# Eight of 31 convolution taps on ScalarE and GpSimd beside VectorE's 23

### What is the reference?

```python
def conv_mixers(h, w_in, conv_a, conv_b, conv_b_bias, ln_g, ln_b, w_out):
    p = h @ w_in
    g_b, g_c, u_a, v_b, gate_b = jnp.split(
        p, [A_WIDTH, 2 * A_WIDTH, 3 * A_WIDTH, 3 * A_WIDTH + B_WIDTH], axis=-1)
    y_a = g_b * dwconv(g_c * u_a, conv_a)      # 3 taps
    u = v_b * jax.nn.sigmoid(gate_b)
    u = dwconv(u, conv_b) + conv_b_bias        # 31 taps
    y_b = jax.nn.silu(layernorm(u, ln_g, ln_b))
    return jnp.concatenate([y_a, y_b], axis=-1) @ w_out
```

### Which lines change?

ScalarE copies the padded u of a round from PSUM to SBUF. It multiplies the copy by eight taps: three products behind the short part's centre tap, five behind the cast of ya_hi and ahead of the side job's next steps. GpSimd adds the products in one running sum. Product 0 is the sum's start; the others alternate between two slots. GpSimd's adds stand in its queue between the weight subtractions. VectorE starts at the ninth tap when the copy is made, takes 10 taps ahead of the short part instead of 12, and adds GpSimd's sum at the end.

```diff
+    SIDE_TAPS = 8
+    def side_sum(t):
+        return upad[:, (t + 1) % 4, 0:CW]
+    def side_product(t, j):
+        return upad[:, (t + 2 + j % 2) % 4, 0:CW] if j else side_sum(t)
...
     # ScalarE, long_gate
+            act.wait_ge(*gated["u", t])
+            if t:
+                act.wait_ge(*tapped["conv_b", t - 1])
+            S.copy(upad[:, t, :], u_padded).then_inc(*evacuated.tick(("u", t)))
             steps(mod_work, 2)
+        def side_products(t):
+            for j in range(SIDE_TAPS):
+                if j == 0:
+                    act.wait_ge(*evacuated["u", t])
+                if j > 2:
+                    act.wait_ge(*pooled["conv_b", t, j - 2])
+                S.activation(side_product(t, j), upad[:, t, j:j + CW], ACT.Copy, scale=param("conv_b", j * 4 + t)
+                             ).then_inc(*side_made.tick((t, j)))
+                yield
         def short_mixer(t):
+            side = side_products(t)
...
                          scale=param("conv_a", 4 + t)).then_inc(*centred.tick(("conv_a", t)))
+            steps(side, 3)
             steps(mod_work, 2)
             casts("in_ab", t)
             act.wait_ge(*gated["ya", t])
             S.copy(ya_hi[:, t, :], ps(("in_ab", t), 2)[:, 0:TALL]).then_inc(*hi_made.tick(("ya", t)))
+            for _ in side:
+                pass
             steps(mod_work, 2)
...
     # VectorE, long_convolution
-            V.tensor_scalar(conv[:, t, :], u_padded[:, 0:CW], param("conv_b", t), param("conv_b_bias", t),
+            dve.wait_ge(*evacuated["u", t])
+            V.tensor_scalar(conv[:, t, :], u_padded[:, SIDE_TAPS:SIDE_TAPS + CW], param("conv_b", SIDE_TAPS * 4 + t),
...
-            for j in range(1, 31):
+            for j in range(SIDE_TAPS + 1, 31):
...
+            dve.wait_ge(*tapped["conv_b", t, 30])
+            dve.wait_ge(*pooled["conv_b", t, SIDE_TAPS - 1])
+            V.tensor_tensor(conv[:, t, :], conv[:, t, :], side_sum(t), ALU.add).then_inc(*tapped.tick(("conv_b", t)))
...
-                steps(taps, 12)
+                steps(taps, 10)
...
     # GpSimd
+        side = None
+        def side_adds(t):
+            for j in range(1, SIDE_TAPS):
+                pool.wait_ge(*side_made[t, j])
+                if j > 1:
+                    pool.wait_ge(*pooled["conv_b", t, j - 1])
+                G.tensor_tensor(side_sum(t), side_sum(t), side_product(t, j), ALU.add
+                                ).then_inc(*pooled.tick(("conv_b", t, j)))
+                yield
         for i in range(len(pieces)):
...
             G.tensor_tensor(w_lo[q][:, 0:size], raw[i % NRAW][:, 0:size], f32(w_hi[q][:, 0:size]), ALU.subtract
                             ).then_inc(*weight_lo.tick(i))
+            name, idx = pieces[i]
+            if name == "in_ab" and idx < 4:
+                side = side_adds(idx)
+                steps(side, SIDE_TAPS if idx == 3 else 2)
+            elif name == "in_ab" and idx >= 12 and side:
+                steps(side, 2 if idx < 16 else SIDE_TAPS)
```

More of the change, by code:

```diff
@@ L370, in build @@
     stuck, scanned, squeezed = signal("stuck"), signal("scanned"), signal("squeezed")
-    weight_hi = signal("weight_hi")
+    weight_hi, side_made = signal("weight_hi"), signal("side_taps_made")
     hi_made, evacuated, activated = signal("hi_made"), signal("evacuated"), signal("activated")
@@ L381, in build @@
     softened, copied, combined = signal("softened"), signal("copied"), signal("combined")
-    weight_lo = signal("weight_lo")
+    weight_lo, pooled = signal("weight_lo"), signal("added_by_gpsimd")
     banks = Banks(known, signals)
@@ L1902, in long_convolution @@
         def long_convolution(t):
-            V.tensor_scalar(conv[:, t, :], u_padded[:, 0:CW], param("conv_b", t), param("conv_b_bias", t),
-                            ALU.mult, ALU.add).then_inc(*tapped.tick(("conv_b", t, 0)))
+            dve.wait_ge(*evacuated["u", t])
+            V.tensor_scalar(conv[:, t, :], u_padded[:, SIDE_TAPS:SIDE_TAPS + CW], param("conv_b", SIDE_TAPS * 4 + t),
+                            param("conv_b_bias", t), ALU.mult, ALU.add).then_inc(*tapped.tick(("conv_b", t, SIDE_TAPS)))
             yield
-            for j in range(1, 31):
+            for j in range(SIDE_TAPS + 1, 31):
                 dve.wait_ge(*tapped["conv_b", t, j - 1])
@@ L1909, in long_convolution @@
                                        conv[:, t, :], ALU.mult, ALU.add
-                                       ).then_inc(*tapped.tick(("conv_b", t, j), *([("conv_b", t)] if j == 30 else [])))
+                                       ).then_inc(*tapped.tick(("conv_b", t, j)))
                 yield
+            dve.wait_ge(*tapped["conv_b", t, 30])
+            dve.wait_ge(*pooled["conv_b", t, SIDE_TAPS - 1])
+            V.tensor_tensor(conv[:, t, :], conv[:, t, :], side_sum(t), ALU.add).then_inc(*tapped.tick(("conv_b", t)))
         def long_gate(t):
```

### What does the profiler show before the change?

The page is one execution under the profiler, slowest core; times in us unless marked ns, Lnnn a source line. Parts: engine busy times, 40 slices in busy tenths (PEclk is TensorE's granted clock), DMA queues, the critical chain, the costliest instruction groups (busy, mean ns, idle before and its releaser), DMA issues.

```text
span 3047.9 us, 33582 instructions
## 1 busy us (share of the span) xinstructions
PE 2766.6 (91%) x13796; PEld 2209.1 (72%) x13796; DVE 1171.8 (38%) x2007; ACT 1016.9 (33%) x1585; POOL 832.6 (27%) x359
## 2 busy tenths in 40 slices
PE   3998899999999988999999799977789899799996
PEld 2776678888888865578888677866655588688885
DVE  3567343313223346443223325324445421341423
ACT  2111332213212326443333346422344332343422
POOL 0221132222222220044444332310110144244442
PEclk6999899999999999999999899877779999899998
DMA  5333123323221210023232321111100022222221
GB/s 202 126 126 118 42 77 124 104 90 119 90 94 53 75 62 1 17 81 104 90 104 80 106 70 51 65 63 50 45 25 21 28 97 100 90 97 97 97 95 64
DMA packets 72281, 247.04 MB, mean 81 GB/s; under 512 B 8128, under 2 KB 8640, under 8 KB 72128
## 3 DMA queue, kind: packets, MB, share of 16 engines
q1 hardware_dynamic: 53424, 186.83, 17.9%
q10 hardware_dynamic: 18704, 58.05, 5.4%
HBM read 240.66 MB, written 4.19 MB: 80 GB/s over the span
## 4 chain that ended last, share of the span: by engine, by line
PE 83%; DVE 9%; ACT 4%; DMA 1%; issue 1%; POOL 0%; ACTq 0%; DVEq 0%
PE psum L566 21%; PE psum L567 20%; PE psum L568 20%; PE psum L697 2%; PE psum L645 1%; DVE conv L1908 1%; PE psum L780 1%; PE psum L596 1%; PE psum L598 1%; PE psum L597 1%; PE psum L800 1%; DVE scratch L1787 1%; PE psum L1055 1%; PE psum L790 1%; PE psum L609 1%
## 5 line engine op out<-in xcount | busy, mean ns | idle before, releaser
L2406 POOL TENSOR_TENSOR w_lo<-w_raw,w_hi 128x1024 fp32r<-128x1024 f32 (+2 forms) x355 | 832.4, 2349 | 2182.6 <-ACT w_hi L1106 2182.5
L566 PE MATMUL psum<-h_hi,w_hi 128*128 128x512 f32 (+1 forms) x2128 | 799.0, 375 | 3.4 <-DVE psum L1921 3.4
L567 PE MATMUL psum<-h_lo,w_hi 128*128 128x512 f32 (+1 forms) x2128 | 786.2, 369 | 0.0
L568 PE MATMUL psum<-h_hi,w_lo 128*128 128x512 f32 (+1 forms) x2128 | 785.3, 369 | 0.0
L1787 DVE SCALAR_TENSOR_TENSOR scratch<-psum,params,scratch 128x511 f32<-128x511 f32 (+3 forms) x416 | 277.3, 686 | 573.7 <-ACT scratch L1177 529.4
L1106 ACT CAST w_hi<-w_raw 128x1024 fp32r<-128x1024 f32 (+2 forms) x355 | 358.3, 1010 | 370.1 <-PE psum L568 226.4
L566 PEld LDWEIGHTS psum<-h_hi,w_hi 128*128 128x128 f32 x2128 | 407.1, 191 | 92.8 <-issue 19.0
L567 PEld LDWEIGHTS psum<-h_lo,w_hi 128*128 128x128 f32 x2128 | 407.2, 191 | 67.3 <-issue 1.9
L568 PEld LDWEIGHTS psum<-h_hi,w_lo 128*128 128x128 f32 x2128 | 406.4, 191 | 68.0
L566 PE MATMUL psum<-g_hi,w_hi 128*128 128x512 f32 (+1 forms) x704 | 257.9, 366 | 7.2 <-DVE g_lo L1811 7.2
L567 PE MATMUL psum<-g_lo,w_hi 128*128 128x512 f32 (+1 forms) x704 | 257.3, 366 | 0.0
(11 more groups left out here) (342 smaller groups left out, 3293.3 us busy)
## 6 DMA issues: line engine op xcount, KB each, us to landing
w_raw<-in_up SPq DMA_DIRECT2D x132, 512.0 KB, 3.6
mod_ring<-in_mod ACTq DMA_DIRECT2D x80, 512.0 KB, 4.3
w_raw<-in_down SPq DMA_DIRECT2D x48, 512.0 KB, 3.7
w_raw<-in_gate SPq DMA_DIRECT2D x24, 512.0 KB, 3.6
w_raw<-in_in_ab SPq DMA_DIRECT2D x20, 512.0 KB, 3.7
w_raw<-in_down_end SPq DMA_DIRECT2D x24, 384.0 KB, 3.0
mod_first<-in_mod SPq DMA_DIRECT2D x16, 512.0 KB, 18.3
w_raw<-in_xbc SPq DMA_DIRECT2D x16, 512.0 KB, 3.6
```

What stands on the lines that cost most here:

```text
L566: T.matmul(to, hi[:, k, :], a_hi, start=k == 0, stop=False)
L567: T.matmul(to, hi[:, k, :], a_lo, start=False, stop=False)
L568: ins = T.matmul(to, lo[:, k, :], a_hi, start=False, stop=k == kt - 1)
L2406: G.tensor_tensor(w_lo[q][:, 0:size], raw[i % NRAW][:, 0:size], f32(w_hi[q][:, 0:size]), ALU.subtract).then_inc(*weight_lo.tick(i))
```

### How long did it take before?

| What | Value |
|---|---|
| Median of three runs | 3040.83 us (3040.47 to 3049.36) |
| Profiled execution, its own time | 3049.38 us |
| Its span in the trace | 3047.9 us |
| TensorE matmul busy | 2766.6 us (91%) |
| VectorE busy | 1171.8 us (38%) |
| ScalarE busy | 1016.9 us (33%) |
| GpSimd busy | 832.6 us (27%) |
| Taps 1 to 30 of the long convolution (L1908) | 125.8 us in 120 instructions, 1048 ns each |

### What was predicted before the run?

The prediction took TensorE to bound the stage, waiting for ScalarE's copy of mod_row at each short branch's end. It summed 3040.8 + 30 - 2.5 to about 3068 us, range 3057 to 3079, with chance 0.91 of slower.

### Did it help?

The kernel now needs 1.1% more time.

The kernel with the change takes 3078.72 us (median of four runs, 3077.08 to 3081.10) against 3043.66 us before (four runs, 3040.47 to 3049.36): ratio 1.0114, 95% interval 1.0094 to 1.0133. It is slower by 35 us, inside the predicted range and 0.3 us under its upper end.

What follows compares the result with a forecast made beforehand.

Steps and rivals of the forecast that it cites:

- The wait: End of rounds 0 to 2, ahead of mod_row: product, adds 3 and 4, subtraction, add 5, last product, about 10 us.
- VectorE's saved taps: Rounds other than the last: VectorE's taps run beside TensorE's products, so fewer of them are worth nothing.
- The tail: Last round: VectorE's 11 remaining taps become 5 and an add, ending near 307.6 instead of 310.2, -2.5 us.
- The way to "not slower": GpSimd keeps pace, five products delay mod_row 4.6 us in three rounds, tail gains 5.5: about 3049 us; 0.06 within 0.3%.
- main term: Rounds 0, 1 and 2: the wait of about 10 us in front of mod_row hits each, +30 us.

### Why was the prediction right, and where its sum was off?

**The main cause.** TensorE loses the time in front of the modulation turn at the end of rounds 0 to 2. ScalarE copies the row that the turn needs, and the change put five of the eight tap products ahead of that copy in ScalarE's queue, paced by GpSimd's adds. The turn starts 11.26 us after the cast of ya_hi (the high half of the short branch's result) begins, where it started 1.34 us after it, and the three rounds are longer by 30.35 us. With the copy moved ahead of the five products and all work kept, the rounds fall back from 195.00 to 164.38 us (164.65 before the change) and the kernel takes 3045.91 us, ratio to before 0.9993 (0.9984 to 1.0002).

**The wait was sized right.** The prediction laid the wait out as a product, two adds, a subtraction, an add and a product, about 10 us; the trace has 0.87, 1.88, 1.87, 2.34, 1.88 and 0.9 us plus small gaps, 9.92 us more than before. Each part was shown by itself: without the adds the turn starts 5.57 us after the cast, so 4.23 us are the products; with the subtraction moved ahead of GpSimd's third add the wait falls by 2.01 us. Three times 10 was forecast as +30. Three times 9.92 is 29.8, and the rounds grew by 30.35.

**VectorE's saved taps were worth nothing in the rounds.** This held: with mod_row's copy ahead of the five products VectorE still has its shorter list of taps, and the three rounds take 164.38 us, against 164.65 with all 31 taps on VectorE.

**The tail went the other way.** The step that failed is "the add ends near 307.6 instead of 310.2: -2.5 us". The tail, from the end of the short branch's gate product to the start of the mean in the fourth round, grew from 14.82 to 17.61 us, +2.8. The prediction let VectorE's five last taps run right behind the low half of that result (ya_lo) and took GpSimd's sum as the limit. But VectorE's queue holds a small add that reads the turned modulation ahead of those taps, and so the delay of mod_row reached VectorE as well: 8.19 us of idle time. That small add stands in the timeline of VectorE before the change, just ahead of the 11 taps:

```profile
298.24 0.15 DVE L1770 TENSOR_TENSOR mod<-psum,params 128x8 f32<-128x8 f32 x1
298.31 11.87 DVE L1908 SCALAR_TENSOR_TENSOR conv<-psum,params,conv 128x798 f32<-128x798 f32 x11
```

GpSimd's sum was complete at 332.62 us, while the taps ended at 337.5. With the last taps moved ahead of that small add in the fourth round, the tail falls to 14.89 us.

**A second loss lay behind the first.** Once the taps were freed, VectorE's final add met a GpSimd subtraction and took 3.04 us instead of 0.99. With GpSimd held back until that add was done and mod_row copied first, the tail is 13.33 us, 1.5 us less than before the change. GpSimd's sum was complete 12.2 us after the gate product there (287.75 to 299.93), 1.1 us later than the prediction had it, so that 1.5 and not 2.5 us were to be had. That is all that the side path saved, and at 3043.42 us, ratio 0.9991 (0.9977 to 1.0005), the time does not show it.

**The way to "not slower" was priced nearly right in the rounds.** The prediction gave 4.6 us of products in three rounds, 13.8 us, as the least delay. Without GpSimd's adds the wait grew by 4.23 us in each round, 12.7 us in all. The rounds grew by 13.8 us (178.44 less 164.65), but that the two sums agree is chance: round 0 grew by 6.43 us and the others by 4.00 and 3.36. That kernel takes 3056.88 us. The 5.5 us that the tail was to give back there were again mostly lost: it went from 14.82 to 14.03, since the taps still stood behind the turned modulation.

**The sum.** The forecast was 3068 and the median 3078.72. Of the 10.7 us between them 5.3 are the tail (-2.5 against +2.8), 2.8 the median of before, which rose from 3040.83 to 3043.66 us with a fourth run, and 0.4 the rounds. The remaining 2.2 us are less than the scatter of the kernel before (3040.47 to 3049.36 us) and are not explained. Against a later and larger set of the kernel before, 14 runs with a median of 3046.45 us, though not run beside it, the change costs 32.3 us, and the rounds and the tail make 33.1. So the main term was right in mechanism and size; that the time still lies in the range, 0.3 us under its upper end, is luck, since the tail had the wrong sign.

### What carries over to other kernels?

Work moved to an idle engine is paid for by what stands behind it in that engine's queue: find the next instruction there that a busy engine waits for, and put the new work behind it. When two engines alternate on two slots, add up the whole ping-pong with everything else that stands in either queue. Ask for every queue downstream what else waits for the instruction that came late; here TensorE and then VectorE both stood for the same copy.

### What did the runs show of the hardware?

**VectorE's add of two SBUF tensors and GpSimd's subtraction excluded each other.** VectorE's final add of 128x798 took 0.99 to 1.00 us in all four rounds with the change, where GpSimd was idle. With mod_row copied first it took 3.04 to 3.09 us in all four rounds, each time beside a GpSimd subtraction that had begun 0.15 us before it. With GpSimd held back in the fourth round, the add took 0.99 us there and 3.09 us in the other three. GpSimd's side of one such meeting, in the kernel with mod_row copied first:

```profile
144.57 5.49 POOL L2448 TENSOR_TENSOR w_lo<-w_raw,w_hi 128x1024 fp32r<-128x1024 f32 x2
```

These two subtractions took 5.49 us, where two took 4.66 with VectorE on its taps. The times fit VectorE waiting until the first ended (2.1 us more for the add) and the second waiting for VectorE (0.8 us more for the pair). The five taps, which read one operand from PSUM, ran beside two subtractions in the fourth round with the change at their usual 1.07 us each. The Trainium skill ("SBUF — State Buffer", section "SBUF: two separate sides") states that the pair of ports which the two engines share is an exclusive lock, held for a whole instruction by whichever starts first, and that a VectorE instruction with two SBUF inputs needs it. By that rule the add stands until the subtraction ends, and the runs agree: 3.04 to 3.09 us against 0.99.

**The clock after a short wait of TensorE.** In rounds 0 to 2 before the change TensorE's 512-column matmuls followed each other every 0.43 us for a stretch after the wait and every 0.23 us elsewhere, the two levels of 1.2 and 2.4 GHz, and the granted clock of each round was 0.94. In the kernel with mod_row copied first and GpSimd held back in the fourth round, the wait of 1.80 us at the end of round 1 was followed by that stretch and the wait of 1.80 us at the end of round 2 was not:

```profile
151.36:206.09 54.73, 51.90 (x324) 43.13 (x320) 33.08 (x35) 17.32 (x20) 25.87 (x12) 0.94 0.38 125
206.09:257.61 51.52, 48.70 (x324) 40.56 (x320) 33.01 (x35) 17.29 (x20) 25.96 (x12) 1.00 0.38 124
```

These are the windows of two rounds (stretch, us, busy time of the engines, granted clock, DMA share, GB/s). With a granted clock of 1.00 the round took 51.52 us instead of 54.73, so the slow stretch, with the slower turn of mod_row ahead of it, cost 3.2 us, and it did not follow every such wait. Why it stayed away once is open. With the change TensorE stands idle for 11.7 us there, and some 7, 9 and 10 matmuls at 0.43 us follow in rounds 0 to 2, against 7, 12 and 11 before, so the longer wait did not make this part dearer.
